# Seven pre-norm sums of squares in two float32r passes over a high and a low half

**Trace summary.** How to read it: one execution, slowest core, us unless ns; L and a number is a source line. 1 busy time by engine, 2 the same in 40 slices (tenths; PEclk the granted TensorE clock), 3 DMA queues, 4 the chain that set the end, 5 groups by cost and what they waited for, 6 DMA issues and landing times.

```text
span 2331.4 us, 28966 instructions
## 1 busy us (share of the span) xinstructions
PE 2303.4 (99%) x10614; PEld 1846.1 (79%) x10614; DVE 1282.1 (55%) x1665; ACT 817.3 (35%) x1113; POOL 95.8 (4%) x82
## 2 busy tenths in 40 slices
PE   9999999999999999999999999999999999999999
PEld 8766888888865788888887777888887887888886
DVE  5454543444689744444547867554456665654553
ACT  5376432322413532322334555222224223322222
POOL 0000000000000000000004311000001001000002
PEclk9999999999999999999999999999999999999999
DMA  5210323332464233232332112333322322323321
GB/s 198 82 45 28 100 92 98 99 100 92 162 177 116 66 97 99 91 103 95 104 104 64 55 45 73 110 99 96 98 95 64 117 93 78 109 90 100 99 91 54
DMA packets 64791, 220.05 MB, mean 94 GB/s; under 512 B 8576, under 2 KB 8960, under 8 KB 64448
## 3 DMA queue, kind: packets, MB, share of 16 engines
q1 hardware_dynamic: 64704, 218.85, 29.6%
HBM read 208.62 MB, written 2.10 MB: 90 GB/s over the span
## 4 chain that ended last, share of the span: by engine, by line
PE 93%; DVE 3%; ACT 2%; issue 1%; DMA 0%; POOL 0%; SPq 0%; DVEq 0%; ACTq 0%; POOLq 0%
PE ps L1573 85%; PE ps L1835 1%; PE ps L2036 1%; PE ps L2062 1%; PE ps L1943 1%; DVE cv L1139 1%; PE ps L1817 0%; DVE wlo L825 0%; PE ps L2052 0%; PE ps L2041 0%; PE ps L1850 0%; ACT whi L367 0%; ACT sl L516 0%; PE ps L2069 0%; ACT sl L514 0%
## 5 line engine op out<-in xcount | busy, mean ns | idle before, releaser
L1573 PE MATMUL ps<-xh,whi 128*128 128x512 f32 x1764 | 698.3, 396 | 2.9 <-DVE wlo L886 1.1
L1573 PE MATMUL ps<-xh,wlo 128*128 128x512 f32 x1764 | 688.1, 390 | 0.0
L1573 PE MATMUL ps<-xl,whi 128*128 128x512 f32 x1764 | 687.8, 390 | 0.0
L825 DVE TENSOR_TENSOR wlo<-raw,whi 128x1024 fp32r<-128x1024 f32 x380 | 473.7, 1247 | 242.8 <-ACT whi L367 233.4
L367 ACT ACTIVATE whi<-raw 128x1024 fp32r<-128x1024 f32 x380 | 398.9, 1051 | 493.7 <-PE ps L1573 491.9
L1573 PE MATMUL ps<-yh,whi 128*128 128x512 f32 x1116 | 436.8, 391 | 2.3 <-DVE yl L999 1.4
L1573 PE MATMUL ps<-yh,wlo 128*128 128x512 f32 x1116 | 434.8, 390 | 0.0
L1573 PE MATMUL ps<-yl,whi 128*128 128x512 f32 x1116 | 434.6, 389 | 0.0
L1573 PEld LDWEIGHTS ps<-xh,whi 128*128 128x128 f32 x1764 | 332.0, 188 | 82.0 <-issue 7.7
L1573 PEld LDWEIGHTS ps<-xl,whi 128*128 128x128 f32 x1764 | 332.0, 188 | 70.6 <-issue 3.8
L1573 PEld LDWEIGHTS ps<-xh,wlo 128*128 128x128 f32 x1764 | 331.7, 188 | 69.7
(11 more groups left out here) (247 smaller groups left out, 1833.2 us busy)
## 6 DMA issues: line engine op xcount, KB each, us to landing
raw<-stream SPq DMA_DIRECT2D x380, 512.0 KB, 3.5
u<-ub SPq DMA_DIRECT2D x118, 67.0 KB, 2.3
tapw<-taps SPq DMA_DIRECT2D x1, 3584.0 KB, 11.6
h<-x_t SPq DMA_DIRECT2D x8, 256.0 KB, 6.0
raw<-stream SPq DMA_DIRECT2D x8, 256.0 KB, 6.1
out_t<-h SPq DMA_DIRECT2D x8, 256.0 KB, 2.0
const<-consts SPq DMA_DIRECT2D x1, 1089.0 KB, 8.8
vec<-vecs SPq DMA_DIRECT2D x1, 180.0 KB, 8.6
```

The costliest lines, as they stand in the source:

```text
L825: dve.tensor_tensor(wlo[:, a.slot], raw[:, a.slot], whi[:, a.slot].bitcast(F32), ALU.subtract)\
L1573: mm = pe.matmul(out, lhs, rhs, start=first and n == 0, stop=last and n == 2)
```

**Starting point.**

| | before |
|---|---|
| median of 3 runs | 2332.28 us (2332.14 to 2333.54) |
| profiled execution, its own time / span | 2333.2 / 2331.4 us |
| TensorE (PE) busy | 2303.4 us, 99% |
| VectorE (DVE) busy | 1282.1 us, 55% |
| ScalarE (ACT) busy | 817.3 us, 35% |
| mean granted TensorE clock | 0.998 of full speed |
| longest single TensorE wait | 2.2 us |

**Reference program.**

```python
def _rms_f32(xf, g):
    return xf * lax.rsqrt(jnp.mean(xf * xf, axis=-1, keepdims=True) + EPS) * g

# first block: mixers are hybrid ("hyb"), then conformer_conv ("pw")
for layer in range(DEPTH):
    hn = rms_norm(h, mix_norm[layer])
    h = h + mixer(hn)
    h = h + swiglu(rms_norm(h, ffn_norm[layer]), ...)        # "ff0", "ff1"
# second block: mixers are diff_attention ("da"), then short_conv ("sc")
for i in range(DEPTH):
    x = x + rmsnorm(mixer(rmsnorm(x, norm_mixer_pre[i])), norm_mixer_post[i])
    x = x + rmsnorm(sq_relu_mlp(rmsnorm(x, norm_mlp_pre[i]), ...), norm_mlp_post[i])   # "mlp0", "mlp1"
```

**Patch.** For the seven pre-norms other than the first, ScalarE copies `acc` to float32r (`sums[:, 0]`), VectorE writes the rest to `sums[:, 1]`, and `row_sum` multiplies both by a float32r matrix of ones. `sums` lies in the memory of `lnb` and `rrow`, which are free at that time. In ff0, ff1 and pw the sum is moved from behind the first tile to behind the second. The ones move into the constants that exist in float32r, an unused mask goes, and some semaphores are merged.

```diff
-NEXACT = 5 * P
+NEXACT = 6 * P
...
+        early = ExitStack()
+        with early:
+            sums = sb("sums", [P, 2, T], F32R, early)
         lnb = sb("lnb", [P, T])
         rrow = sb("rrow", [P, T])
...
+        IN_HALVES = ("ff0", "pw", "ff1", "da", "mlp0", "sc", "mlp1")
...
                 if preload:
                     act.preload_act_table_set(LN_EXP)
+                if name in IN_HALVES:
+                    act.wait_ge(acc_ready, ACC[name] + ADDS[name])
+                    act.wait_ge(rrow_ready, SUM[name])
+                    act.activation(sums[:, 0], acc[:], ACT.Copy).then_inc(sum_hi, 1)
                 act.wait_ge(sum_ready, SUM[name] + 1)
...
+            def total_lo(name):
+                dve.wait_ge(sum_hi, IN_HALVES.index(name) + 1)
+                dve.tensor_tensor(sums[:, 1], acc[:], sums[:, 0].bitcast(F32), ALU.subtract).then_inc(sum_lo, 1)
...
             def swiglu(f, t0, following):
                 name = f"ff{f}"
+                total_lo(name)
                 dve.wait_ge(rrow_ready, SUM[name] + 1)
...
+            total_lo("pw")
             dve.wait_ge(rrow_ready, SUM["pw"] + 1)
...
             for j in range(3):
                 split_lo(Tile(T_DV + j))
+            total_lo("da")
             dve.wait_ge(s("lam_e"), 1)
...
                 for j in range(AHEAD):
                     split_lo(Tile(t0 + j))
+                total_lo(name)
                 dve.wait_ge(rrow_ready, SUM[name] + 1)
...
             for j in range(AHEAD):
                 split_lo(Tile(T_SC + j))
+            total_lo("sc")
             dve.wait_ge(rrow_ready, SUM["sc"] + 1)
...
+                elif name in IN_HALVES:
+                    pe.wait_ge(sum_lo, IN_HALVES.index(name) + 1)
+                    pe.matmul(ps[:, bank], cst_r("ones"), sums[:, 0], start=True, stop=False)
+                    mm = pe.matmul(ps[:, bank], cst_r("ones"), sums[:, 1], start=False, stop=True)
                 else:
                     pe.wait_ge(acc_ready, ACC[name] + ADDS[name])
                     mm = pe.matmul(ps[:, bank], cst("ones"), acc[:], start=True, stop=True)
...
                 tile(Tile(t0), 0, xh, xl, x_ready, 8 * PRE[name])
+                tile(Tile(t0 + 1), 1, xh, xl)
                 row_sum(name)
-                for j in range(1, RING):
+                for j in range(2, RING):
                     tile(Tile(t0 + j), j, xh, xl)
...
             tile(Tile(T_PW1), 0, xh, xl, x_ready, 8 * PRE["pw"])
-            row_sum("pw")
             for n in range(1, 2 * KB):
                 tile(Tile(T_PW1 + n), n % RING, xh, xl)
+                if n == 1:
+                    row_sum("pw")
```

More of the change, by code:

```diff
@@ L88 @@
 for _name, _n in (("ident", P), ("negtri", P), ("negones", P), ("neg_sb", P), ("neg_da", P),
-                  ("ones", P), ("blk64", P), ("later64", P), ("mask_sb", P), ("chunk", 2), ("cos", T), ("sin", T)):
+                  ("ones", P), ("blk64", P), ("later64", P), ("chunk", 2), ("cos", T), ("sin", T)):
     _consts[_name] = (_at, _n)
@@ L227, in build @@
         sum_ready = sem("sum_ready")
+        sum_hi, sum_lo = sem("sum_hi"), sem("sum_lo")
         colsum_ready = sem("colsum_ready")
@@ L244, in s @@
             return S[name]
-        for n in ("exact_ready sb_sph sb_spl wglr_in wglr_hi wglr_lo q_hi q_lo glt_ready glr_done glr_evac warm warm_done first_hi first_lo gq_done gate_x gate_abs gate_exp gate_ln la_ready suf_ready "
+        for n in ("exact_ready sb_sph sb_spl wglr_in wglr_hi wglr_lo q_hi q_lo glt_ready glr_done warm warm_done first_hi first_lo gq_done gate_x gate_act la_ready suf_ready "
                   "kd_ready kend_ready dec_ready upd_ready state_ready go_ready gsq_ready gsum_ready "
@@ L252, in build @@
                   "ln_s1 ln_acc mean_mm mean_neg mean_sq ln_var cen_again ln_t ln_s "
-                  "lam_p lam_s lam_e lam_ready "
+                  "lam_s lam_e lam_ready "
                   "da_sh da_shs da_rc da_qn da_vh da_s da_max da_exp da_rcp da_r1 da_t da_a da_T da_aT da_o da_sq da_sum "
@@ L453, in _ @@
             act.wait_ge(s("gate_x"), 1)
[L454 to L458, removed]
+            act.activation(A["gt"][:].rearrange("p (t k) -> p t k", t=TB), ps[:, 0:TB, 0:KEYS], ACT.Abs).then_inc(s("gate_act"), 1)
+            act.wait_ge(s("gate_act"), 1)
+            act.activation(A["gt"][:], A["gt"][:], ACT.Exp, scale=-1.0).then_inc(s("gate_act"), 1)
+            act.wait_ge(s("gate_act"), 2)
+            act.activation(A["gt"][:], A["gt"][:], ACT.Ln, bias=1.0).then_inc(s("gate_act"), 1)
             for n in range(T_GV + 1, T_GR):
@@ L924, in _ @@
             dve.wait_ge(s("glr_done"), 1)
-            dve.tensor_copy(A["glr"][:], ps[:, 2, 0:P]).then_inc(s("glr_evac"), 1)
+            dve.tensor_copy(A["glr"][:], ps[:, 2, 0:P]).then_inc(s("glt_ready"), 1)
             split_lo(Tile(T_GV))
             dve.wait_ge(small_in[3], 16)
-            dve.wait_ge(s("gate_ln"), 1)
+            dve.wait_ge(s("gate_act"), 3)
             dve.scalar_tensor_tensor(A["la"][:], ps[:, 0:TB, 0:KEYS], 0.0,
@@ L1259, in _ @@
             a = _cols["lam"]
-            dve.tensor_tensor(lamt[:, 0], vec[:, a:a + 4:2], vec[:, a + 1:a + 4:2], ALU.mult).then_inc(s("lam_p"), 1)
+            dve.tensor_tensor(lamt[:, 0], vec[:, a:a + 4:2], vec[:, a + 1:a + 4:2], ALU.mult).then_inc(s("lam_ready"), 1)
             for j in range(3):
                 split_lo(Tile(T_DV + j))
+            total_lo("da")
             dve.wait_ge(s("lam_e"), 1)
@@ L1286, in rope @@
                                          ALU.mult).then_inc(evac_done, 1)
-                dve.wait_ge(s("lam_ready"), 1)
+                dve.wait_ge(s("lam_ready"), 2)
                 dve.wait_ge(evac_done, t.count)
@@ L1723, in _ @@
             wide(Tile(T_GV + 1), 1, 2, 512, bank=4)
-            pe.wait_ge(s("glr_evac"), 1)
+            pe.wait_ge(s("glt_ready"), 3)
             pe.wait_ge(small_in[2], 16)
@@ L1982, in _ @@
                     pe.wait_ge(evac_done, T_DV)
-                    pe.wait_ge(s("lam_p"), 1)
+                    pe.wait_ge(s("lam_ready"), 1)
                     pe.matmul(ps[:, 2, 0:2], cst("ones"), lamt[:, 0], start=True, stop=True).then_inc(s("lam_s"), 1)
@@ L2290, in _constants @@
     put("neg_da", np.where(c <= p, 0.0, NEG))
-    put("mask_sb", p < c)
     put("chunk", p // 64 == np.arange(2)[None, :])
```

**Predicted.** The prediction took TensorE, busy for 99% of the span, to bound the kernel. Its terms, -2.8 + 10.0 + 3.2 = +10.4 us, gave 2342.7 us, with a range of 2338 to 2351.

**After the run.** New time over old: 1.0063, so slower.

The changed kernel takes 2347.70 us (median of 6, 2347.22 to 2348.81) against 2332.32 us (median of 6, 2332.14 to 2333.61): 15.4 us more between the medians; the ratio of the two is put at 1.0063, with a 95% interval of 1.0052 to 1.0074. The profiled span is 2346.0 us against 2331.4, 14.6 us longer.

A forecast was written before the change was run, and what follows sets the result against it.

The forecast's parts named there:

- Direction and mechanism: In da, mlp0, sc and mlp1 copy and subtraction end late, idling TensorE 3.2 to 3.35 us each; slower, chance 0.87.
- The sum: 10.4 us forecast: Whole kernel: -2.8 us from cheaper sums, +10.0 from waits in mlp0, sc and mlp1, +3.2 from da's wait.
- the upper side of the range: Whole kernel, up to 2351 us: pauses over 3 us might lower the granted clock and add more time.
- The gain of 0.40 us a sum: At all seven sums: two float32r passes cost 0.46 us instead of 0.86 for fp32, 2.8 us together.
- One tile later costs nothing in ff0, pw and ff1: A second tile (24 passes, 5.5 us) hides the chain; the four-bank ring should absorb the later row factor.
- the least sure: In pw, where VectorE is busiest, absorbing the later row factor was held least sure; no size given.
- The strongest way to the other side: Both splits over before TensorE reaches the sum: only the gain left, 2329.5 us; not slower (faster 0.05, same 0.08).

**Why the prediction was right, and what it left out of the sum.**

The kernel became slower by 15.4 us because in four of the seven stages (da, mlp0, sc, mlp1) the float32r halves of the sum of squares are made late. In three of them their copy and subtraction stand behind weight splits (the same two operations on a tile of weights) that themselves wait for TensorE's second tile; in da the copy stands behind a split that waits for the third tile and behind a table load of 1.28 us. TensorE therefore stands for 3.1 us at each of these four sums, 12.3 us together, and behind three of the four waits its clock fell to the lower level and cost 1.6 us each, 4.8 us together. Where the cheaper sum can be read alone, in the other three stages, it gives back 0.3 to 0.4 us.

- *Direction and mechanism: right.* The forecast read from the order of instructions on each engine that the copy and the subtraction come last and that TensorE has nothing to do meanwhile. It put mlp1's sum at some 3.35 us later than before (its own times, 1986.87 and 1990.2, make 3.33); in the trace it starts 3.45 us behind the last pass instead of 0.23, 3.2 us later. For da it forecast 3.2 us; the trace shows the sum 3.2 us later against the products ahead of it (4.03 us instead of 0.81), with the table load in the chain as forecast. With copy and subtraction issued ahead of those splits, and nothing else altered, the kernel took 2331.34 us against 2333.30 for the kernel before, and no wait was left. The Trainium skill says of ScalarE and VectorE that they are strict first-in, first-out queues ("TensorE: Matmul & The Clock Gate", Part 1, under "Architectural detail"); the trace agrees: at mlp1's sum `acc` was complete at about 1995.3, yet the copy began at 1998.12, right behind the split, although ScalarE had stood idle for 0.31 us ahead of that split.

- *The sum: 10.4 us forecast, 15.4 measured, inside the range.* What the sum lacked is the clock, which the prediction left to the upper side of the range ("a falling granted clock would add more"). It fell behind three of four waits: granted 0.57 on average over 4 us, passes 0.43 us apart instead of 0.23. With the waits filled with products that nobody reads the clock stayed at 1.00, the sums as late, and the span shrank from 2346.0 to 2340.8 us: 4.8 us by the three stages, and 0.4 ahead of the seven sums. That kernel took 2343.53 us, 10.2 us over the kernel before (2333.30), close to the forecast's sum. So close a match is in part luck: in its trace the seven stages add 10.7 us, and 1.3 us that no term of the forecast covers are won ahead of them, so that the span is 9.4 us longer. The Trainium skill names the same two levels, 1.2 and 2.4 GHz ("TensorE: Matmul & The Clock Gate", Part 1); no trace here shows a third.

- *The gain of 0.40 us a sum: right where it is alone.* By the start of the last addition into `acc` in each stage, a mark that all traces have, ff0, pw and ff1 became 0.32, 0.42 and 0.43 us shorter. That an fp32 product is worth some four passes (0.86 us against 0.23, 3.7 times) is what the Trainium skill states too ("FP8 and Floating Point Precision", TensorE Precision Notes: "True FP32: 4 passes through PE array"). In the other four, with the copy and the subtraction issued ahead of the splits, only 0.10 to 0.27 us of it came out. In mlp0 TensorE then starts the fifth tile 0.39 us behind the pass before it, where 0.23 is usual and the kernel before has 0.23: it comes there earlier than the first tile has left its bank (that ends at 1448.80, the fifth tile starts at 1448.95). mlp1 shows the same 0.39 there, and sc 0.34 one pass later. By 40 passes behind their sums mlp0, sc and mlp1 have gained 0.21, 0.27 and 0.17 us, about what their whole stages gain, so the traces put most of the missing part at this place. In da 0.41 us are gained by then and 0.3 of them are lost later in the stage; where was not followed up. The timed runs do not tell that kernel from the kernel before.

- *One tile later costs nothing in ff0, pw and ff1: right.* There the sum was moved behind a second tile to hide the copy and the subtraction, and the forecast was that the later row factor would be absorbed. In ff0 the first tile leaves its bank 4.1 us later than before, at 278.80 instead of 274.66, and at the sixth tile VectorE is ahead again. VectorE's timeline in ff0, the first and the sixth tile, before and then after:

```profile
274.66 0.69 DVE L837 TENSOR_TENSOR tg<-ps,rrow 128x512 f32<-128x512 f32 x1 [3.21 <-ACT rrow L392]
...
300.19 0.69 DVE L837 TENSOR_TENSOR tu<-ps,rrow 128x512 f32<-128x512 f32 x1 [1.88 <-PE ps L1573]
```

```profile
278.80 0.69 DVE L846 TENSOR_TENSOR tg<-ps,rrow 128x512 f32<-128x512 f32 x1 [6.86 <-ACT rrow L401]
...
298.87 0.69 DVE L846 TENSOR_TENSOR tu<-ps,rrow 128x512 f32<-128x512 f32 x1 [0.69 <-PE ps L1592]
```

  The sixth tile leaves its bank 1.3 us earlier than before (298.87 against 300.19; 0.9 of them the stage began earlier), and its wait is again one for TensorE: the four banks and VectorE's idle time took the delay up. Nor did pw, named as the least sure, lose anything.

- *The strongest way to the other side* asked that the weight splits be over before TensorE comes to the sum. They are not, because they wait for the very tile that the sum follows. What made the change no loss was not faster splits but their place, behind the sum's halves: 2331.34 us, as told above.

**What to carry to other kernels.**

Before an operand that TensorE waits for is made on ScalarE or VectorE, list what stands ahead of it in those queues and what that waits for: here 1.3 us of new work became a wait of 3.1 us because it stood behind splits, in one stage behind a split and a table load, that could only start when TensorE reached the same place. A product cheaper by 0.40 us is worth nothing if its operands come later than the place that it had. And an idle stretch of TensorE is to be priced with the clock that may fall behind it: 1.6 us on top of 3.1 here.

**What the runs showed of the hardware.**

The same wait did not always bring the clock down. Behind waits of 3.09, 3.07 and 3.07 us (da, mlp0, mlp1) it fell to 1.2 GHz, behind sc's of 3.07 us it stayed at 2.4, and the kernel before, whose longest single wait is 2.2 us, shows no fall behind any of these sums. What decides between the two outcomes of equal waits was not tried. Nor was a wait of 3 us needed: in the kernel before, between 125 and 130 us, TensorE waited for 1.4 and 2.1 us and was busy for 1.69 of the 5 us, and behind that the granted clock was 0.58 (130 to 135 us). So the longest single wait of a trace, with which the prediction compared its new pauses, did not tell by itself whether the clock fell. At the lower level float32r passes of 512 columns start 0.43 us apart, at the higher one 0.23, so what a fall costs can be read from the starts of the passes as well as from the column of the granted clock.
